# One convolution mixer: VectorE gates before the next weight split, and its taps run over four channel blocks

**Profile.** How to read it: one execution, slowest core, us unless ns; L and a number is a source line. 1 busy time by engine, 2 the same in 40 slices (tenths; PEclk the granted TensorE clock), 3 DMA queues, 4 the chain that set the end, 5 groups by cost and what they waited for, 6 DMA issues and landing times.

```text
span 1748.8 us, 24334 instructions
## 1 busy us (share of the span) xinstructions
PE 1646.7 (94%) x9424; PEld 1423.7 (81%) x9424; DVE 1060.6 (61%) x1331; ACT 830.7 (47%) x1018; POOL 41.8 (2%) x80
## 2 busy tenths in 40 slices
PE   6999895899999999899999998988999989999998
PEld 5888794688888888798788887967888879878887
DVE  4566778666667666645566666465566654555665
ACT  4445544454445454535454454454544444544444
POOL 7000000000000000000000000000000000000000
PEclk9999997999999999999999998999999999999999
DMA  7565541356555555453265654425655555046552
GB/s 249 178 208 175 168 145 49 100 189 200 182 194 185 190 178 192 146 168 121 73 207 171 208 174 160 142 97 168 192 193 177 183 198 163 1 129 208 173 187 97
DMA packets 197255, 284.89 MB, mean 163 GB/s; under 512 B 8816, under 2 KB 149136, under 8 KB 197184
## 3 DMA queue, kind: packets, MB, share of 16 engines
q1 hardware_dynamic: 193488, 271.09, 47.5%
q0 software_dynamic: 3552, 12.28, 2.1%
q10 hardware_dynamic: 144, 0.52, 0.1%
HBM read 282.81 MB, written 1.05 MB: 162 GB/s over the span
## 4 chain that ended last, share of the span: by engine, by line
PE 86%; DVE 8%; ACT 4%; issue 1%; DMA 0%; DVEq 0%; POOL 0%; POOLq 0%; ACTq 0%
PE ps L1366 49%; PE ps L1437 21%; PE ps L1439 10%; DVE mx L1137 2%; DVE w_lo L947 1%; PE ps L1601 1%; PE ps L1386 1%; DVE xt L1006 1%; PE ps L1657 1%; DVE xn L969 1%; ACT shared L834 1%; PE ps L1645 1%; ACT xt L660 1%; DVE x_res L973 0%; DMA gain<-in_norm_g_dram 0%
## 5 line engine op out<-in xcount | busy, mean ns | idle before, releaser
L947 DVE TENSOR_TENSOR w_lo<-raw,w_hi 128x2048 fp32r<-128x2048 f32 x257 | 587.9, 2291 | 417.2 <-ACT w_hi L616 417.2
L616 ACT CAST w_hi<-raw 128x2048 fp32r<-128x2048 f32 x257 | 489.0, 1905 | 139.9 <-PE ps L1366 99.8
L1437 PE MATMUL ps<-xt,w_hi 128*128 128x512 f32 x1536 | 544.1, 398 | 0.0
L1439 PE MATMUL ps<-xt,w_lo 128*128 128x256 f32 x1536 | 431.2, 281 | 0.0
L1437 PEld LDWEIGHTS ps<-xt,w_hi 128*128 128x128 f32 x1536 | 288.6, 188 | 71.3
L1366 PE MATMUL ps<-xt,w_hi 128*128 128x256 f32 x1616 | 296.2, 285 | 4.5 <-issue 2.4
L1439 PEld LDWEIGHTS ps<-xt,w_lo 128*128 128x128 f32 x1536 | 290.0, 189 | 1.9
L1366 PE MATMUL ps<-w_hi,xt 128*128 128x512 f32 (+1 forms) x736 | 239.5, 408 | 28.5 <-DVE xt L1006 12.4
L1366 PEld LDWEIGHTS ps<-xt,w_hi 128*128 128x128 f32 x1616 | 255.2, 194 | 6.2 <-issue 2.6
L1366 PE MATMUL ps<-xt,w_lo 128*128 128x256 f32 x808 | 230.0, 285 | 0.0
L1366 PE MATMUL ps<-w_hi,ht_hi 128*128 128x512 f32 x528 | 207.2, 392 | 0.0
(11 more groups left out here) (213 smaller groups left out, 1298.6 us busy)
## 6 DMA issues: line engine op xcount, KB each, us to landing
raw<-in_ffn_w_gate_dram SPq DMA_DIRECT2D x132, 512.0 KB, 4.0
raw<-in_ffn_w_up_dram SPq DMA_DIRECT2D x132, 512.0 KB, 4.9
raw<-in_ffn_w_down_dram SPq DMA_DIRECT2D x132, 512.0 KB, 4.2
raw<-in_fox_w_in_dram SPq DMA_DIRECT2D x24, 512.0 KB, 4.5
raw<-in_a_w_in_dram SPq DMA_DIRECT2D x24, 512.0 KB, 4.5
raw<-in_w_kv_dram SPq DMA_DIRECT2D x16, 512.0 KB, 5.0
raw<-in_ab_w_in_dram SPq DMA_DIRECT2D x14, 512.0 KB, 4.8
gain<-in_norm_g_dram POOLq DMA_DIRECT2D x12, 512.0 KB, 4.1
```

What stands on the lines that cost most here:

```text
L616: nc.scalar.copy(w_hi[slot][:, :], raw[slot][:, :]).then_inc(hi_made, 1)
L947: nc.vector.tensor_tensor(w_lo[slot][:, :], raw[slot][:, :], w_hi[slot][:, :].bitcast(F32), ALU.subtract).then_inc(lo_made, 1)
L1437: nc.tensor.matmul(ps[:, GU_LOOP + b, :], w_hi[slot][:, cols], xt[:, kb, :], start=kb == 0, stop=False)
L1439: ins = nc.tensor.matmul(ps[:, GU_LOOP + b, 0:S], w_lo[slot][:, cols], xt_hi[:, kb, :], start=False, stop=kb == KB - 1)
```

**Timings so far.**

- time, median of 3 runs: 1751.82 us (1751.68 to 1752.38)
- the profiled execution's own time: 1750.6 us
- its span in the profile: 1748.8 us
- mean granted TensorE clock: 0.974 of full speed
- PE busy: 1646.7 us (94%)
- DVE busy: 1060.6 us (61%)
- ACT busy: 830.7 us (47%)
- taps, L1137: 120 operations, 480 ns each in the median, 237.0 to 312.7 us
- DVE on the chain that ended last, taps at L1137: 2% of the span
- the mixer, 231 to 327 us: DVE busy / PE busy: 76.8 / 70.3 us of 96

**Computes.**

```python
def _conv_module(u, gate, w, b, ln_g, ln_b):
    a = u * jax.nn.sigmoid(gate)                  # the gate
    y = conv1d(a, w) + b                          # causal, depthwise: 31 taps, 512 channels, 256 positions
    yf = (y - mean(y)) * rsqrt(var(y) + EPS) * ln_g + ln_b
    return silu(yf)

def _mixer_even(h, w_in, ..., w_out):             # once, in the first of four layers
    z = h @ w_in                                  # u, gate, q, k, v
    a_out = _conv_module(u, gate, ...)
    b_out = _swa_sinks(q, k, v, sinks)            # 8 heads, window 128
    return concatenate([a_out, b_out], axis=-1) @ w_out
```

**Change tried.** The taps get one counter for each pair of channel blocks, and are walked in steps. Step j does tap j of blocks 0 and 1, and tap j - 10 of blocks 2 and 3, where those exist; so steps 0 to 9 and 31 to 40 have two operations, and steps 10 to 30 have four. At a0, VectorE makes low halves up to piece p+3 only, gates, does six steps, makes the low half of p+4, and does four more steps. It does four steps at a1, five at q0 and none at kv, and the steps in `mix` and `conv_end` follow from `TAPS_AT`.

| taps (operations) | a0 | a1 | q0 | kv | head step 0 | 1 | 2 to 8 | 9, 10 | conv_end |
|---|---|---|---|---|---|---|---|---|---|
| before | 28 | 34 | 0 | 10 | 0 | 2 | 4 each | 4 each | 14 |
| after | 12 + 8 | 16 | 20 | 0 | 0 | 4 | 4 each | 8 each | 20 |

```diff
-TAPS_AT = (5, 0, 1, 2, 2, 2, 2, 2, 2, 2, 2, 2)
+TAPS_AT = (0, 1, 1, 1, 1, 1, 1, 1, 1, 2, 2)
+LEAD = 10
...
-            def taps(group, first, last):
+            def tap(group, j):
+                for n, b in enumerate((2 * group, 2 * group + 1)):
+                    if j == 0:
+                        ins = nc.vector.tensor_scalar(acc[:, b, :], a_pad[:, b, 0:S], conv_cols[:, b, 0:1],
+                                                      conv_cols[:, b, TAPS:TAPS + 1], ALU.mult, ALU.add)
+                    else:
+                        dve.wait_ge(conv_made[group], 2 * j + n - 1)
+                        ins = nc.vector.scalar_tensor_tensor(
+                            out=acc[:, b, :], in0=a_pad[:, b, j:j + S], scalar=conv_cols[:, b, j:j + 1],
+                            in1=acc[:, b, :], op0=ALU.mult, op1=ALU.add)
+                    ins.then_inc(conv_made[group], 1)
+
+            def taps(first, last):
                 for j in range(first, last):
...
+                    if j < TAPS:
+                        tap(0, j)
+                    if 0 <= j - LEAD < TAPS:
+                        tap(1, j - LEAD)
 
             def proj(s):
...
-                lo_upto(last + RING - (steps[steps.index(s) + 1]["kind"] != "proj"))
+                lo_upto(last + RING - (what == "a0" or steps[steps.index(s) + 1]["kind"] != "proj"))
                 if what[0] == "a":
...
                     if group == 0:
-                        taps(0, 0, 14)
+                        taps(0, 6)
+                        lo_upto(last + RING)
+                        taps(6, LEAD)
                     else:
-                        taps(0, 14, TAPS)
-                if what == "kv":
-                    taps(1, 0, TAPS_AT[0])
+                        taps(LEAD, LEAD + 4)
+                if m == SWA and what == "q0":
+                    taps(LEAD + 4, LEAD + 9)
...
                     if m == SWA:
-                        taps(1, sum(TAPS_AT[:i + 1]), sum(TAPS_AT[:i + 2]))
+                        taps(LEAD + 9 + sum(TAPS_AT[:i]), LEAD + 9 + sum(TAPS_AT[:i + 1]))
...
             def conv_end():
-                taps(1, sum(TAPS_AT), TAPS)
+                taps(LEAD + 9 + sum(TAPS_AT), LEAD + TAPS)
...
-                                pe.wait_ge(conv_made, 2 * TAPS * (b // 2 + 1))
+                                pe.wait_ge(conv_made[b // 2], 2 * TAPS)
```

More of the change, by code:

```diff
@@ L310, in program @@
         conv_ready = sem("conv_ready")
-        conv_made = sem("conv_made")
+        conv_made = [sem(f"conv_made{g}") for g in range(2)]
         mean_made = sem("mean_made")
@@ L1124, in ffn @@
                 lo_upto(end)
-            def taps(group, first, last):
-                n0, b0 = 2 * TAPS * group, 2 * group
-                for j in range(first, last):
[L1131 to L1140, removed]
+            def tap(group, j):
[10 more added lines that the diff above has]
+            def taps(first, last):
+                for j in range(first, last):
+                    if j < TAPS:
+                        tap(0, j)
+                    if 0 <= j - LEAD < TAPS:
+                        tap(1, j - LEAD)
             def proj(s):
```

**Effect.** Run time stayed within half a per cent, down by 0.17%.

| | before | after |
|---|---|---|
| median of 20 runs each | 1751.51 us (1749.43 to 1752.92) | 1747.39 us (1746.12 to 1751.55) |
| ratio, with its 95% interval | | 0.9983 (0.9976 to 0.9990) |
| the profiled execution's own time | 1750.6 us | 1751.21 us |
| its span | 1748.8 us | 1749.5 us |

The change makes the kernel 3.0 us faster by the ratio, which compares means (1751.5 x 0.0017; 1.8 to 4.2 us by the interval). The medians lie 4.1 us apart, as the changed kernel's runs aren't spread evenly: 11 of the 20 lie between 1746.1 and 1747.5 us, five near 1749 and four above 1751. The profiled execution after is one of the four longest of its 20 and not shorter than the one before, so its span says nothing.

What follows compares the result with a forecast made beforehand. VectorE was taken to set the mixer's end. Heads 6 us earlier, mostly handed back by moved taps, bring p+9's low half, on which the output projection waits, 2.8 us earlier: 1749.0 us, range 1746.8 to 1751.4.

Steps and rivals of the forecast that it cites:

- the 0.2% that was held likeliest: Whole kernel: time within 0.2% of before, given a chance of 0.57; faster by more had 0.36, slower 0.07.
- Heads 6 us earlier: Mixer, start of the attention heads: 4.0 + 6.3 - 2.2 - 2.1 = 6 us earlier, most of it handed back.
- Gating first takes away a wait: At a0, VectorE idled 4.39 us before p+4's low half, then gated; the gate now starts about 4.0 us earlier.
- Waits of 2.1 us: Ahead of the heads, VectorE waits for high halves: 1.7 us at p+6 and perhaps 0.4 us at p+8.
- Two more at head step 1 cost 0.8 us: Among the mixer's heads, two more taps at head step 1 cost VectorE 0.8 us of the earlier start.
- Eight taps at head steps 9 and 10, 3.2 us less the 0.9 us idle before: Last head steps: eight more taps cost 3.2 us, of which 0.9 fills the idle time before p+9's low half.
- Last tap and output product end together: Mixer's end: projection ends about 312.1 us, the 20 taps near 312.8, just as the mean's second pair of blocks wants them.
- Four blocks in turn don't shorten a tap: VectorE's taps: operations without a dependence stand as far apart as the rest, 0.396 us start to start, so no gain.
- The way to the other side: Heads held by ScalarE and half-clocked TensorE; early start brings nothing, eight taps cost: 1754.9 us; slower was given 0.07.
- The projection's 7.2 us, carried over from before: Mixer's output projection: runs for 7.2 us behind p+9's low half, to about 312.1 us.

**Why the prediction was right, and which of its steps were off.**

The prediction was 1749.0 us, 2.8 us less than before, within 1746.8 to 1751.4. Measured were a median of 1747.39 us and a ratio of 0.9983 (0.9976 to 0.9990), 3.0 us less. By the ratio the change is worth 0.17%, inside the 0.2% that was held likeliest, but the interval reaches 0.24%, so the side of that line isn't certain. The profiles below are one of the kernel before, two of the changed kernel ("first" and "second"), and one of each variant; times in them are counted from the start of ScalarE's copy that evacuates a0, the mixer's first projection, and "stretch" is the time from there to VectorE's first low half behind the convolution. Weight pieces are counted from the mixer's first, p: the changed kernel gates ahead of the low half of p+4, it waits for the high halves of p+6 and p+8, and p+9 is the output projection's third piece.

**The main cause.** VectorE's in-order queue sets when the mixer's output projection can start, by the low half of its third weight piece (p+9), and the change gets VectorE to the attention heads 6.1 us earlier (37.54 us behind the evacuation of a0 in place of 43.61). It does so by having 56 taps ahead of the heads in place of 72. Before, that low half waited 0.87 us for its high half, which ScalarE makes only behind the last head's copy, so nothing but earlier heads could bring it forward; after, the high half is there first, and VectorE's own 16 taps at the last two steps are what it follows. The low half then starts 3.0 and 3.8 us earlier in two profiles, and the mixer's stretch, 96.84 us before, takes 94.51 and 93.18 us. With the new places alone, and the early gate undone, the stretch was 93.26 us. That kernel's time doesn't show as much: its ratio is 0.9992 (0.9983 to 1.0001), at most 3.0 us where the stretch gained 3.6, and where its slower executions lost the rest is open.

**Heads 6 us earlier: right, 6.07 measured.** The sum was 4.0 us for the early gate, plus 6.3 for 16 taps fewer, less 2.2 for the low half behind the gate, less 2.1 of waits for high halves.

**"Gating first takes away a wait": true, but it earns nothing here.** This is how the sum is to be read, and the prediction didn't: it counted the gate's 4.0 us as a gain and the wait for the high half of p+6 as a cost, and the wait is the gate's own. VectorE stands idle for 1.74 us ahead of that low half until ScalarE has made its high half, which needs TensorE to be through with the second projection, and in ScalarE's queue also stands behind that projection's evacuation and a table load of 1.28 us (242.27 to 243.55 us in the first profile). With the gate put back behind the low half of p+4, the heads started at 37.55 us and the stretch was 93.26 us, against 37.54 and 93.18 in the second profile. With the early gate alone, on the old places, it did earn 1.6 us (95.27 us), since there VectorE got to that low half after its high half was made. So the two parts overlap and don't add: 1.6 us for the early gate alone, 3.6 for the new places alone, 3.7 for both.

**Waits of 2.1 us: right.** From the start of one low half to the next VectorE takes 2.2 us where it doesn't wait. At p+6 it took 4.02 us, so the wait cost 1.8 us (1.74 us of it idle in the profile), and at p+8 2.43 us, so 0.2 us, where 0.4 had been set down.

**"Two more at head step 1 cost 0.8 us": neither shown nor excluded.** From the first maximum to the end of the last head's copy the heads took 28.9 us before, and 29.75 and 28.98 us in the two profiles after. But TensorE's clock moves this time by as much as the term: it was 28.1 to 29.0 us in three profiles with the old places, and 29.0 to 29.8 us in five with the new. What the two profiles after differ by lies at the last heads' copy, for which VectorE waits 1.71 us in the first and 0.74 us in the second: the matmuls ahead of it took 2.35 us, nearly all at half clock, in the first and 1.36 us at full clock in the second.

**Eight taps at head steps 9 and 10, 3.2 us less the 0.9 us idle before: right.** In the second profile 6.07 - 0.08 (the heads) - (3.17 - 0.87) gives 3.7 us, and 74.44 - 70.66 = 3.8 us was measured. In the first the heads' 0.85 us bring it to 2.9, and 3.0 was measured. With eight of the changed kernel's taps left out of the convolution, the low half began 1.46 us earlier than in the second profile and the stretch was 1.46 us shorter; against the first, whose last heads ran at half clock as this kernel's did, they were 2.2 and 2.8 us. In the kernel before, however, moving taps behind that low half was worth nothing: with six moved the ratio was 1.0000 (0.9991 to 1.0009), as VectorE only waited 3.25 us for the high half. The move pays only with earlier heads. (The prediction's four terms, 6.0 - 0.8 - 3.2 + 0.9, make 2.9 us and not 2.8.)

**Last tap and output product end together: right.** 20 taps took 8.0 us. In the second profile the last one ends at 81.2 us, and TensorE wants it at 81.5. With eight more taps moved to the end, TensorE waited, the stretch was 96.3 us, and the time was that of before (1.0006, 0.9995 to 1.0017).

**Four blocks in turn don't shorten a tap: right.** 20 taps in a row over four blocks take 8.00 us in the profile: (8.00 - 0.48) / 19 = 0.396 us from start to start, as before (13.55 us for 34). In the one a tap needs the result of the fourth before it, in the other of the second before it, and the taps stand equally far apart in both. By the page "VectorE: DVE Perf Modes" of the Trainium skill, section "The DRAIN you can't avoid", a flush of the pipe follows every VectorE operation, and leaving out the semaphores between operations doesn't save it. The trace agrees in that the distance doesn't depend on how far off the dependence is; in its records each tap starts 0.08 us before the recorded end of the one ahead of it.

**The way to the other side** (heads held by their round, so that the early start brings nothing) didn't come. The half clock was there: 0.50 at the first heads, over 275 to 280 us before and over 270 to 275 us in both profiles after. The heads' time differs by 0.8 us between the two profiles after, not by 6.

**The projection's 7.2 us, carried over from before: right in one profile of two.** Its first product took 7.92 us in the first profile and 7.29 us in the second, as the granted clock came back to 2.4 GHz later or sooner. So in neither profile did the stretch gain the 2.8 us of the sum: it gained 2.3 us with slow heads and a slow product, and 3.7 us with fast ones. That 2.8 us predicted and 3.0 us measured stand so close is in part luck.

**Only in part explained:** the ratio's 3.0 us against 2.3 and 3.7 us of stretch in two profiles. Later stages add to the scatter: at a norm in the feed-forward part the first profile loses 1.6 us to the clock and the second doesn't. Two profiles don't give the mean of that.

**What to carry to other kernels.**

An engine with an in-order queue that serves two customers (here low halves for TensorE, and taps) is best read as a list of deadlines: find for each item what it must wait for and who waits for it, and move filler to where the queue would wait anyway. Before adding up two savings ahead of one wait, ask what that wait itself waits for: an early start that ends in front of the same high half earns nothing. And filler may be moved behind a deadline only until its own deadline is reached: with eight taps too many at the end, TensorE got them 1.5 us late, and since it had stood idle for 2.76 us and came back at 1.2 GHz, the stage lost another 1.6 us.

**What the runs showed of the hardware.**

One kernel's executions differ by more than this change: 20 runs of the changed kernel lie between 1746.1 and 1751.6 us. The two profiles of it (1751.2 and 1745.8 us) do the same work in the same order. TensorE stands idle for 1.53 us between two feed-forward blocks in both; around that pause (520 to 545 us) one has a mean granted clock of 0.93 and the other 1.00. At the mixer's output projection the same 24 matmuls took 7.92 and 7.29 us, and among the last heads the same nine matmuls took 2.35 us, nearly all at half clock, and 1.36 us at full clock. The page "TensorE: Matmul & The Clock Gate" of the Trainium skill, section "What's actually happening", calls the number of slow matmuls "run-variable", and the two profiles agree. So a gain of 3 us is best read between marks inside the stage, and over more than one profile.
